# Block 0's first-layer expert outputs computed beside its choice and kept in DRAM, and half of the second table's bf16 stores moved to block 1

## The chip, the cores and the metric

The kernel runs on the 8 cores of one Trainium2 chip. Each core computes one of the 8 batch elements with the same program, and the cores share nothing. The time is that of the slowest core, in microseconds (us) on the device. A core has five engines with a program each: TensorE (PE, matrix products), VectorE (DVE), ScalarE (ACT), GpSimd (POOL, here only an issuer of DMAs that change the data type) and SyncE (SP, an issuer of plain DMAs). They meet at semaphores only. All of a core's DMAs run on its 16 DMA engines.

## The reference, cut to what matters

After a mixer (recurrence and attention) every token goes through a retrieval over 16384 one-neuron experts:

```
q = (xt @ w_pq).reshape(N, PEER_HEADS, PEER_QDIM)
s1 = einsum('nhc,kc->nhk', q[..., :half], peer_k1); s2 = ... q[..., half:], peer_k2
t1, i1 = top_k(s1, 16); t2, i2 = top_k(s2, 16)
top_s, top_pos = top_k(t1[..., :, None] + t2[..., None, :], 16)      # per head
ids = ...; g = softmax(top_s)
act = gelu(einsum('td,thkd->thk', xb, peer_u[idb])) * gb
y = einsum('thk,thkd->td', act, peer_v[idb])
```

A per-layer embedding (PLE) and a last norm follow.

## The kernel before

The kernel does not gather experts. It computes every expert for every token and multiplies by a gate matrix that is zero except at the chosen ones. Its stages are: a norm (phase 1), the recurrence (2), attention (3), the output projection with the second norm (4, tiles of 128 rows), and then one long stretch of numbered slots, g = -66 to 275, that all five engines walk through in program order (`for g in range(FIRST, LAST)` in each program). A phase ends at a barrier of all engines.

In the slots the 2048 tokens are four blocks of 512. The 128 x 128 experts are 128 rows of 128, taken two at a time: step z = 64 b + k handles rows 2k and 2k+1 for block b.

- `hidden(z, i2)` (line 822, PE): 8 products of 128x512 for each half i2, `uT` (normed tokens) with `ut` (first table), into banks 0 and 1. It waits for the DMA of `ut` (3 buffers) and for the gelu of step z-1 (`s_hg`), which frees the banks.
- `gelu(z)` (line 1092, ACT) writes `hg`; `gated(z)` (line 1411, DVE) multiplies it with the gates `gld` into `act`.
- `expert_out(u, tt, i0)` (line 835, PE): four slots later, 16 products per slot with `vt` (second table, groups u of 8 rows, 2 buffers); `add_rows` (line 1425, DVE) adds them up.
- The choice of block c runs 64 slots ahead of its experts, so that of block 0 has slots -66 to -5 to itself. With o = g - 64(c-1): `query` and `key_scores` on PE (lines 767, 777) for o up to 14, `rank_halves` on DVE for o = 0 to 15, then four tiles of `choose_pairs`, `places`, `chosen_keys`, `chosen_gates` (8 slots each), `choice_transposes` on PE, 32 `onehots(n)` on DVE (lines 1398 to 1401, slots o = 25 to 58) and, one slot after each, `gate_matrix(n, v)` in quarters v = 0 to 3 (line 797, PE), which `gate_copy` (line 1069, ACT) takes out of banks 4 and 5 into `gstage`. `onehots(n)` waits until gate matrix n-2 has been issued.
- In a slot PE's order is: half 0 of `hidden`, quarter 0 of the choice, half 1, quarter 1, half of `expert_out`, quarter 2, the other half, quarter 3. ACT's order is quarter 0, gelu, quarters 1 to 3.

Both expert tables come as f32. The first is cast into DRAM (`u_bf`) by 32 DMAs of `cast_tables` (line 503, two 32 KB pieces of output per DMA engine): 12 in phase 2, 15 in attention, 5 issued from slot -50 on. The second is loaded as f32 with a cast in block 0 (`vt<-peer_v`, line 546), and each of its 16 groups is stored as bf16 (`store_v_bf`, line 438, SP), from which blocks 1 to 3 load it. Each `wq` (line 529) is 128 columns of the query weights, also cast on the way. POOL issues, in its program's order, `wq`, `vt`, `ut` and the casts; SP issues rows, gates and the stores. A DMA issuer waits for its semaphores in order, and what stands behind waits with it.

Of the kernel before, what the change touches and what calls it, by code (L numbers as in the profile page):

```python
# [67 lines left out]
def build(nc):  # L68
# [32 lines left out]
    v_d = nc.dram_tensor("v_rows", [T, 512], BF16, kind="Internal").ap()  # L101
    gate_d = nc.dram_tensor("gates", [64, 128, 4096], BF16, kind="Internal").ap()
# [115 lines left out]
    hg = [A.alloc(f"hg{j}", [128, 2, 512], BF16) for j in range(2)]  # L218
# [88 lines left out]
    s_yst = [sem(f"rows_with_experts_stored{j}") for j in range(NYA)]  # L307
    s_hps, s_hg, s_gm = sem("hidden_full"), sem("hidden_gelu"), sem("hidden_gated")
# [57 lines left out]
    def sync_program(e):  # L366
# [69 lines left out]
        def store_v_bf(u):  # L436
            e.wait_ge(s_vt[u % 2], 16 * (u // 2 + 1))
            e.dma_start(out=vb_d[u * GI:(u + 1) * GI].rearrange("i p d -> p i d"), in_=vt[u % 2][:]).then_inc(s_vbf[u % 2], 16)
# [59 lines left out]
    def pool_program(e):  # L498
# [18 lines left out]
        for bc in range(15):  # L517
# [4 lines left out]
        phase_end(e, 3)  # L522
        phase_end(e, 4)
# [16 lines left out]
        def load_v(u):  # L540
# [33 lines left out]
    def tensor_program(e):  # L574
# [325 lines left out]
    def scalar_program(e):  # L900
# [683 lines left out]
```

## Time and profile before

| | us |
|---|---|
| median of 3 runs | 3291.66 |
| the 3 runs | 3282.47 to 3298.6 |
| profiled execution | 3321.04 |
| its span on core 1, the slowest | 3319.5 |
| spans of the 8 cores | 3261.5 to 3319.5 |
| PE busy | 2646.4 (80%) |
| DVE busy | 2013.6 (61%) |
| DMA, mean over the span | 175 GB/s |

The profile is of core 1. Phase 4 stands at 629 to 741 us, the slots before g = 0 at 741 to 1085, those of block 0 at 1085 to 1662, of block 1 at 1662 to 2196, of block 2 at 2196 to 2717, of block 3 behind it. PE is the engine that works in nearly all of the time from 1085 on, and is mostly idle in the slots before, where DVE works. A busy time of a stretch says what an engine did there. What ended the stretch is read from the waits and from the order of the rows.

### The profile page before, as it was taken

How to read it: one execution, taken by the hardware profiler on the slowest of the kernel's cores; microseconds unless marked ns; L12 is line 12 of the kernel's file. 1: busy time of each engine (PE TensorE's matmuls, PEld its weight loads, DVE VectorE, ACT ScalarE, POOL GpSimd, SP SyncE). 2: the span in 40 equal slices, each digit the busy share in tenths (PEclk: the TensorE clock that was granted, in tenths of full speed). 3: DMA queues.
4: the chain of work that ended last, by engine and by line, in shares of the span. 5: the costliest groups of instructions: out<-in, count | busy, mean ns of one | idle time of the engine just before them, and what ended most of it. 6: DMA issues, size and time to landing. Idle time of an engine off the chain costs nothing.

```text
span 3319.5 us, 46791 instructions; the slowest of 8 cores (3261.5 to 3319.5 us)
## 1 busy us (share of the span) xinstructions
PE 2646.4 (80%) x14992; PEld 1293.2 (39%) x14992; DVE 2013.6 (61%) x4894; ACT 1205.6 (36%) x1671; POOL 339.9 (10%) x460
## 2 busy tenths in 40 slices
PE   1534787555234998889899999999999998999995
PEld 1211333222122443444445444545444443444442
DVE  2453565435999676777367789746799732333333
ACT  3552555331134222333222244422144423555454
POOL 1000000001000211000111111111111110111110
PEclk9867887797655999989999999999999998999997
DMA  9941655449712999999997576687567687656642
GB/s 166 109 52 44 132 120 111 124 135 139 92 77 102 212 210 230 246 234 231 241 250 168 188 239 205 234 219 191 168 213 220 218 217 234 203 184 209 190 158 84
DMA packets 350703, 580.80 MB, mean 175 GB/s; under 512 B 94464, under 2 KB 231296, under 8 KB 341120
## 3 DMA queue, kind: packets, MB, share of 16 engines
q0 software_dynamic: 169568, 330.07, 44.2%
q1 hardware_dynamic: 180896, 247.74, 24.6%
q8 instruction: 127, 2.08, 0.3%
q14 instruction: 112, 0.92, 0.1%
HBM read 544.99 MB, written 161.48 MB: 213 GB/s over the span
## 4 chain that ended last, share of the span: by engine, by line
PE 60%; DVE 15%; DMA 15%; issue 6%; ACT 4%; DVEq 1%; ACTq 0%; SPq 0%; POOL 0%; POOLq 0%
PE psall L822 22%; PE psall L835 21%; DMA ut<-u_bf 6%; DMA gates<-gstage 3%; PE psall L767 3%; DMA wq<-peer_wq 2%; PE psall L797 2%; PE psall L872 2%; PE psall L749 2%; DMA xin<-x 2%; DVE ohB L1398 2%; PE psall L777 1%; DVE att_den L1231 1%; DVE ohB L1401 1%; DVE tk_eq L1373 1%
## 5 line engine op out<-in xcount | busy, mean ns | idle before, releaser
L822 PE MATMUL psall<-uT,ut 128*128 128x512 bf16 x4096 | 969.1, 385 | 54.3 <-DMA ut<-u_bf 53.4
L835 PE MATMUL psall<-vt,act 128*128 128x512 bf16 x4096 | 950.8, 380 | 0.0
L822 PEld LDWEIGHTS psall<-uT,ut 128*128 128x128 bf16 x4096 | 395.9, 99 | 497.6 <-issue 82.3
L835 PEld LDWEIGHTS psall<-vt,act 128*128 128x128 bf16 x4096 | 392.5, 98 | 437.9 <-issue 4.1
L1425 DVE TENSOR_TENSOR yacc<-yacc,psall 128x1024 f32<-128x1024 f32 x256 | 312.1, 1219 | 299.4 <-PE psall L835 299.4
L1069 ACT CAST gstage<-psall 128x512 bf16<-128x512 f32 x512 | 292.1, 586 | 508.7 <-PE psall L797 448.9
L1092 ACT ACTIVATE hg<-psall 128x1024 bf16<-128x1024 f32 x256 | 262.2, 1024 | 500.4 <-PE psall L822 499.7
L1411 DVE TENSOR_TENSOR act<-hg,gld 128x1024 bf16<-128x1024 bf16 x256 | 176.0, 687 | 347.5 <-ACT hg L1092 343.6
L537 POOL DMA_DIRECT2D ut<-u_bf x256 | 181.8, 711 | 1732.5 <-PE psall L822 1712.0
L797 PE MATMUL psall<-ohA,ohB 128*128 128x128 bf16 x2048 | 217.4, 239 | 157.9 <-DVE ohB L1401 128.6
L797 PEld LDWEIGHTS psall<-ohA,ohB 128*128 128x128 bf16 x2048 | 164.6, 106 | 273.5 <-issue 188.7
L767 PE MATMUL psall<-uT,wq 128*128 128x512 bf16 x512 | 131.0, 402 | 41.5 <-DMA wq<-peer_wq 41.2
L1225 DVE TENSOR_TENSOR tS<-psall,bias_sb 128x1024 f32<-128x1024 f32 (+2 forms) x76 | 89.4, 1192 | 119.2 <-PE psall L664 52.2
L1398 DVE TENSOR_TENSOR ohB<-tripT,iota_pair 128x2048 bf16<-128x2048 bf16 x128 | 155.8, 1217 | 5.9 <-DVE trip L1381 3.1
L1401 DVE TENSOR_TENSOR ohB<-ohB,tripT 128x2048 bf16<-128x2048 bf16 x128 | 156.0, 1219 | 0.0
L1399 DVE TENSOR_TENSOR ohA<-tripT,iota_pair 128x2048 bf16<-128x2048 bf16 x128 | 156.0, 1219 | 0.0
L1092 ACT ACT_TABLE_LOAD x59 | 75.7, 1283 | 154.8 <-PE psall L822 154.8
L997 ACT ACTIVATE pT<-tS 128x1024 bf16<-128x1024 f32 (+2 forms) x76 | 79.2, 1045 | 127.4 <-DVE tS L1225 127.1
L582 PE MATMUL psall<-identb,nt_xs 128*128 128x128 bf16 x256 | 27.5, 273 | 113.3 <-DVE nt_xs L1160 108.2
L529 POOL DMA_DIRECT2D wq<-peer_wq x64 | 57.1, 893 | 586.1 <-PE psall L767 423.6
L1049 ACT COPY sc<-psall 128x512 f32<-128x512 f32 x64 | 37.5, 586 | 199.7 <-PE psall L777 197.5
L1043 ACT COPY qTt<-psall 128x512 f32<-128x512 f32 x64 | 37.5, 586 | 176.5 <-PE psall L767 176.5
(172 smaller groups left out, 2678.7 us busy)
## 6 DMA issues: line engine op xcount, KB each, us to landing
ut<-u_bf POOLq DMA_DIRECT2D x256, 512.0 KB, 6.0
vt<-v_bf POOLq DMA_DIRECT2D x48, 2048.0 KB, 11.9
gates<-gstage SPq DMA_DIRECT2D x64, 1024.0 KB, 5.3
gld<-gates SPq DMA_DIRECT2D x64, 1024.0 KB, 10.2
u_bf<-peer_ut POOLq DMA_DIRECT2D x32, 1024.0 KB, 13.2
vt<-peer_v POOLq DMA_DIRECT2D x16, 2048.0 KB, 27.7
v_bf<-vt SPq DMA_DIRECT2D x16, 2048.0 KB, 18.5
wq<-peer_wq POOLq DMA_DIRECT2D x64, 256.0 KB, 9.4
```

Of the source, the lines that this page charges most:

```text
L537: e.dma_start(out=ut[z % NUT][:].rearrange("p i k e -> p i (k e)"), in_=ub_d[i1:i1 + 2].rearrange("i p x -> p i x")).then_inc(s_ut[z % NUT ...
L767: ins = e.matmul(bank(4), lhsT=wq[m % NWQ][:, k, :], rhs=uT[:, k, b * 512:(b + 1) * 512], start=(k == 0), stop=(k == 7))
L797: ins = e.matmul(bank(4 + w % 2)[:, t % 4 * 128:(t % 4 + 1) * 128], lhsT=ohB[n % 2][:, t // 2, :, t % 2], rhs=ohA[n % 2][:, t // 2, :, t % ...
L822: ins = e.matmul(bank(i2), lhsT=ut[z % NUT][:, i2, k, :], rhs=uT[:, k, b * 512:(b + 1) * 512], start=(k == 0), stop=(k == 7))
L835: ins = e.matmul(bank(2 + 4 * (tt % 2) + hf), lhsT=act[u % 2][:, i, tt * 128:(tt + 1) * 128], rhs=vt[u % 2][:, i, hf * 512:(hf + 1) * 512] ...
L1069: e.copy(out=gstage[k % 2][:, :, t0:t0 + 4], in_=bank(4 + w % 2).rearrange("p (t i) -> p i t", t=4)).then_inc(s_Gev, 1)
L1092: e.activation(out=hg[z % 2][:], in_=bank_pair(0), func=AF.Gelu_apprx_tanh).then_inc(s_hg, 1)
L1398: dv.step(e.tensor_tensor(out=ohB[n % 2][:], in0=of(1), in1=keys, op=ALU.is_equal))
L1399: dv.step(e.tensor_tensor(out=ohA[n % 2][:], in0=of(0), in1=keys, op=ALU.is_equal))
L1401: e.tensor_tensor(out=ohB[n % 2][:], in0=ohB[n % 2][:], in1=of(2), op=ALU.mult).then_inc(s_oh, 1)
L1411: e.tensor_tensor(out=act[u % 2][:, 2 * pr:2 * pr + 2, :].rearrange("p i (c t) -> p i c t", c=16), in0=hg[z % 2][:].rearrange("p i (c t) - ...
L1425: e.tensor_tensor(out=ya[:], in0=ya[:], in1=psall[:, 1024 + 2048 * (tt % 2):2048 + 2048 * (tt % 2)], op=ALU.add).then_inc(s_yev, 1)
```

## The change

The 64 steps `hidden(z)` and `gelu(z)` of block 0 go from slots 0 to 63 to slots -66 to -3 (`hidden_of`), beside the block's choice. Each result (256 KB) is stored to DRAM by SP (`store_hidden`) and loaded back two slots before it is used (`load_hidden`); `hg` has 3 buffers instead of 2, and `gated(z)` of block 0 waits for the load. With them go the 64 loads of `ut`. The first two loads of `vt` go from the head of the slots to slots -24 and -12. Of the bf16 stores of the second table, the odd groups' go to block 1, so that block 1 loads the odd groups as f32 once more. The five last casts of the first table go from slots -50 to -10 to attention (one, ahead of the load of `wo`) and to the start of phase 4 (four).

```
+    NH0 = 4 * NU
+    def hidden_of(g):
+        if FIRST <= g < FIRST + NH0:
+            yield g - FIRST
+        elif NH0 <= g < 16 * NU:
+            yield g
...
+        def store_hidden(z):
+            e.wait_ge(s_hg, z + 1)
+            e.dma_start(out=hid_d[z], in_=hg[z % NHG][:].rearrange("p i t -> p (i t)")).then_inc(s_hst[z % NHG], 16)
+        def load_hidden(z):
+            e.wait_ge(s_hst[z % NHG], 16 * len(range(z % NHG, NH0, NHG)))
+            if z >= NHG:
+                e.wait_ge(s_gm, z - NHG + 1)
+            e.dma_start(out=hg[z % NHG][:].rearrange("p i t -> p (i t)"), in_=hid_d[z]).then_inc(s_hld[z % NHG], 16)
...
+            for z in hidden_of(g):
+                if z < NH0:
+                    store_hidden(z)
+            if 0 <= g + NHG - 1 < NH0:
+                load_hidden(g + NHG - 1)
...
-            if 0 <= g < 64 and g % 4 == 2:
+            if 0 <= g < 128 and g % 4 == 2 and g // 4 % 2 == g // 64:
                 store_v_bf(g // 4)
...
-        for bc in range(15):
+        for bc in range(16):
             e.wait_ge(s_S, first_unit(bc))
             cast_tables(12 + bc, 13 + bc)
...
         phase_end(e, 3)
+        cast_tables(28, 32)
         phase_end(e, 4)
...
+            src = peer_v_d if u < NU * (1 + u % 2) else vb_d
...
-        load_v(0)
-        load_v(1)
...
-            if g >= 0 and g + NUT < 16 * NU:
-                load_u(g + NUT)
+            for z in hidden_of(g):
+                if z + NUT < 16 * NU:
+                    load_u(z + NUT)
+            if g in (-24, -12):
+                load_v((g + 24) // 12)
...
-            if -50 <= g < 0 and g % 10 == 0:
-                cast_tables(32 + g // 10, 33 + g // 10)
...
-                if 0 <= g < 16 * NU:
-                    hidden(g, i2)
+                for z in hidden_of(g):
+                    hidden(z, i2)
...
-            if z >= 2:
-                e.wait_ge(s_gm, z - 1)
+            if z >= NH0:
+                e.wait_ge(s_gm, z - NHG + 1)
+            elif z >= NHG:
+                e.wait_ge(s_hst[z % NHG], 16 * (z // NHG))
...
-            e.wait_ge(s_hg, z + 1)
+            if z < NH0:
+                e.wait_ge(s_hld[z % NHG], 16 * (z // NHG + 1))
+            else:
+                e.wait_ge(s_hg, z + 1)
```

POOL's issues from the last part of attention to the first slots, before: `u_bf<-peer_ut` are the casts (27 so far), `wo` the output weights of phase 4.

```order
L503 DMA u_bf<-peer_ut 32x16384 x27
L521 DMA wo_106<-w_out 128x8x1024
L529 DMA wq_73_115<-peer_wq 128x8x128
L529 DMA wq_74_116<-peer_wq 128x8x128
L529 DMA wq_75_117<-peer_wq 128x8x128
L546 DMA vt_113_155<-peer_v 128x8x1024
L546 DMA vt_114_156<-peer_v 128x8x1024
L537 DMA ut_110_152<-u_bf 128x2x1024
L537 DMA ut_111_153<-u_bf 128x2x1024
L537 DMA ut_112_154<-u_bf 128x2x1024
L529 DMA wq_73_115<-peer_wq 128x8x128
```

and now, the same place:

```order
L534 DMA u_bf<-peer_ut 32x16384 x28
L552 DMA wo_106<-w_out 128x8x1024
L534 DMA u_bf<-peer_ut 32x16384 x4
L561 DMA wq_73_115<-peer_wq 128x8x128
L561 DMA wq_74_116<-peer_wq 128x8x128
L561 DMA wq_75_117<-peer_wq 128x8x128
L569 DMA ut_110_152<-u_bf 128x2x1024
L569 DMA ut_111_153<-u_bf 128x2x1024
L569 DMA ut_112_154<-u_bf 128x2x1024
L569 DMA ut_110_152<-u_bf 128x2x1024
L561 DMA wq_73_115<-peer_wq 128x8x128
```

A cast moved ahead of `wo`, four casts now stand right behind the barrier at which phase 4 begins, the two `vt` loads are gone from here, and a load of `ut` precedes each later `wq`.

PE in the first slots, before: L767 is a query, L777 its key scores.

```order
L767 MATMUL psall<-uT_48,wq_73_115 128x512 x8
L777 MATMUL psall<-kTs_118,qTt_121 128x128 x4
L767 MATMUL psall<-uT_48,wq_74_116 128x512 x8
L777 MATMUL psall<-kTs_118,qTt_121 128x128 x4
L767 MATMUL psall<-uT_48,wq_75_117 128x512 x8
```

and now, where L857 is `hidden`, L802 the query, L812 the key scores:

```order
L857 MATMUL psall<-uT_48,ut_110_152 128x512 x16
L802 MATMUL psall<-uT_48,wq_73_115 128x512 x8
L857 MATMUL psall<-uT_48,ut_111_153 128x512 x8
L812 MATMUL psall<-kTs_118,qTt_121 128x128 x4
L857 MATMUL psall<-uT_48,ut_111_153 128x512 x8
L802 MATMUL psall<-uT_48,wq_74_116 128x512 x8
```

The first query now stands behind the first `hidden`, which needs `ut`, and each slot has 16 products of 128x512 more.

SP from slot -4 to the first slots of block 0, before: L456 loads gates, L438 stores the second table.

```order
L456 DMA gld_115_157<-gates 128x16x256
L456 DMA gld_116_158<-gates 128x16x256
L438 DMA v_bf<-vt_113_155 128x8x1024
L456 DMA gld_115_157<-gates 128x16x256
L438 DMA v_bf<-vt_114_156 128x8x1024
```

and now (L458 stores, L464 loads the first-layer results, L454 stores the second table):

```order
L458 DMA hidden<-hg_117_159 128x1024
L464 DMA hg_117_159<-hidden 128x1024
L464 DMA hg_118_160<-hidden 128x1024
L464 DMA hg_119_161<-hidden 128x1024
L482 DMA gld_116_158<-gates 128x16x256
L464 DMA hg_117_159<-hidden 128x1024
L464 DMA hg_118_160<-hidden 128x1024
L454 DMA v_bf<-vt_113_155 128x8x1024
L464 DMA hg_119_161<-hidden 128x1024
```

Between two loads of gates stand four loads of `hg` now, and a load of `hg` stands behind each store of the second table.

## Rows read from the trace of the kernel before

**Rows 1.** The page: busy share of the DMA engines, 40 slices of 83 us.

```profile
DMA  9941655449712999999997576687567687656642
```

**Rows 2.** Stretches: length, busy us (PE, PEld, DVE, ACT, POOL), clock, DMA share, GB/s.

```profile
629.00:741.00 112.00, 70.94 (x384) 33.66 (x384) 44.09 (x65) 37.83 (x64) 0.00 (x0) 0.93 0.44 155
741.00:856.00 115.00, 54.77 (x256) 29.93 (x256) 69.88 (x477) 18.75 (x32) 23.02 (x29) 0.75 0.91 132
856.00:1085.00 229.00, 74.69 (x548) 50.69 (x549) 206.69 (x524) 74.14 (x139) 0.93 (x1) 0.51 0.34 92
1085.00:1662.00 577.00, 521.74 (x2766) 255.38 (x2764) 386.64 (x1119) 169.36 (x242) 73.29 (x95) 0.96 1.01 229
1662.00:2196.00 534.00, 520.26 (x2838) 259.24 (x2839) 391.45 (x1128) 168.68 (x240) 73.99 (x96) 0.99 0.74 213
```

**Rows 3.** Waits, 1085 to 1662 us: who for whom, us, times, longest.

```profile
PE psall L822 <- DMA ut<-u_bf: 31.1, 10, 4.8
```

**Rows 4.** DMA issues, 600 to 1085 us: count, size, median us to landing.

```profile
u_bf<-peer_ut POOLq DMA_DIRECT2D x5, 1024.0 KB, 28.3
```

**Rows 5.** DMA queues, 431.5 to 435.9 us, a cast beside loads: packets, MB, share.

```profile
q0 software_dynamic: 16, 0.52, 55.5%
q1 hardware_dynamic: 16, 0.07, 4.2%
```

**Rows 6.** Timeline of DVE: the first addition of phase 4, idle before it.

```profile
635.55 1.28 DVE L1271 TENSOR_TENSOR xrow<-xrow,psall 128x512 f32<-128x512 f32 x2 [6.18 <-PE psall L749]
```

**Rows 7.** DMA issues at 743.3 us: the third `wq` of the slots.

```profile
wq<-peer_wq POOLq DMA_DIRECT2D x1, 256.0 KB, 15.6
```

**Rows 8.** DMA queues, 2350 to 2700 us: q0 has `ut` and `vt<-v_bf`, q1 gates.

```profile
q0 software_dynamic: 12604, 47.96, 40.8%
q1 hardware_dynamic: 23917, 27.76, 25.1%
```

**Rows 9.** Timeline of PE: the fourth query of the slots.

```profile
792.61 3.57 PE L767 MATMUL psall<-uT,wq 128*128 128x512 bf16 x8 [25.53 <-DMA wq<-peer_wq]
```

**Rows 10.** Timeline of PE, start of slots 1 and 2 of block 0.

```profile
1092.19 1.89 PE L822 MATMUL psall<-uT,ut 128*128 128x512 bf16 x8 [0.82 <-ACT hg L1092]
...
1098.26 1.89 PE L822 MATMUL psall<-uT,ut 128*128 128x512 bf16 x8
```

**Rows 11.** Timeline of PE in a slot of block 1 with a gate matrix.

```profile
1886.16 1.89 PE L822 MATMUL psall<-uT,ut 128*128 128x512 bf16 x8
1887.89 0.39 PE L797 MATMUL psall<-ohA,ohB 128*128 128x128 bf16 x4
...
1889.85 0.39 PE L797 MATMUL psall<-ohA,ohB 128*128 128x128 bf16 x4
```

**Rows 12.** Timeline of ACT in the same slot.

```profile
1890.16 1.02 ACT L1092 ACTIVATE hg<-psall 128x1024 bf16<-128x1024 f32 x1 [1.20 <-PE psall L822]
1891.08 0.58 ACT L1069 CAST gstage<-psall 128x512 bf16<-128x512 f32 x1
```

**Rows 13.** Timeline of DVE: one-hots of slots o = 25 and 50.

```profile
894.25 1.21 DVE L1398 TENSOR_TENSOR ohB<-tripT,iota_pair 128x2048 bf16<-128x2048 bf16 x1
...
1049.76 1.22 DVE L1398 TENSOR_TENSOR ohB<-tripT,iota_pair 128x2048 bf16<-128x2048 bf16 x1
```

**Rows 14.** Timeline of PE: the query of slot -2.

```profile
1077.93 3.54 PE L767 MATMUL psall<-uT,wq 128*128 128x512 bf16 x8 [0.34 <-ACT gstage L1069]
```

**Rows 15.** DMA queue, 800 to 845 us: only `wq` in it.

```profile
q0 software_dynamic: 11718, 2.95, 69.5%
```

**Rows 16.** DMA queue, 1250 to 1257 us: a store of the second table.

```profile
q1 hardware_dynamic: 895, 1.83, 78.7%
```

**Rows 17.** DMA queue, 759 to 784 us: only `vt<-peer_v` in it.

```profile
q0 software_dynamic: 2006, 4.19, 107.2%
```

**Rows 18.** DMA issues, 1085 to 1662 us, columns as in rows 4.

```profile
v_bf<-vt SPq DMA_DIRECT2D x16, 2048.0 KB, 18.5
...
vt<-peer_v POOLq DMA_DIRECT2D x14, 2048.0 KB, 26.9
```

More of the change, by code:

```diff
@@ L101, in build @@
     v_d = nc.dram_tensor("v_rows", [T, 512], BF16, kind="Internal").ap()
+    hid_d = nc.dram_tensor("hidden0", [64, 128, D], BF16, kind="Internal").ap()
     gate_d = nc.dram_tensor("gates", [64, 128, 4096], BF16, kind="Internal").ap()
@@ L217, in build @@
     gld = [A.alloc(f"gld{j}", [128, 16, GI, 32], BF16) for j in range(2)]
-    hg = [A.alloc(f"hg{j}", [128, 2, 512], BF16) for j in range(2)]
+    NHG = 3
+    hg = [A.alloc(f"hg{j}", [128, 2, 512], BF16) for j in range(NHG)]
     act = [A.alloc(f"act{j}", [128, GI, 512], BF16) for j in range(2)]
@@ L307, in build @@
     s_yst = [sem(f"rows_with_experts_stored{j}") for j in range(NYA)]
+    s_hst = [sem(f"hidden_stored{j}") for j in range(NHG)]
+    s_hld = [sem(f"hidden_landed{j}") for j in range(NHG)]
     s_hps, s_hg, s_gm = sem("hidden_full"), sem("hidden_gelu"), sem("hidden_gated")
@@ L436, in store_v_bf @@
         def store_v_bf(u):
+            i1 = GI * (u % NU)
             e.wait_ge(s_vt[u % 2], 16 * (u // 2 + 1))
-            e.dma_start(out=vb_d[u * GI:(u + 1) * GI].rearrange("i p d -> p i d"), in_=vt[u % 2][:]).then_inc(s_vbf[u % 2], 16)
+            e.dma_start(out=vb_d[i1:i1 + GI].rearrange("i p d -> p i d"), in_=vt[u % 2][:]).then_inc(s_vbf[u % 2], 16)
+        def store_hidden(z):
[6 more added lines that the diff above has]
+            e.dma_start(out=hg[z % NHG][:].rearrange("p i t -> p (i t)"), in_=hid_d[z]).then_inc(s_hld[z % NHG], 16)
         def load_rows(i):
@@ L543, in load_v @@
                 e.wait_ge(s_yps, 4 * (u - 1))
-            if 2 <= u < NU + 2:
-                e.wait_ge(s_vbf[u % 2], 16 * (u // 2))
-            e.dma_start(out=vt[u % 2][:], in_=(peer_v_d if u < NU else vb_d)[i1:i1 + GI].rearrange("i p d -> p i d")).then_inc(s_vt[u % 2], 16)
+            if u % 2 == 0 and 2 <= u <= NU:
+                e.wait_ge(s_vbf[0], 16 * (u // 2))
+            if u % 2 == 1 and NU + 3 <= u <= 2 * NU + 1:
+                e.wait_ge(s_vbf[1], 16 * ((u - NU - 1) // 2))
+            src = peer_v_d if u < NU * (1 + u % 2) else vb_d
+            e.dma_start(out=vt[u % 2][:], in_=src[i1:i1 + GI].rearrange("i p d -> p i d")).then_inc(s_vt[u % 2], 16)
         for m in range(NWQ):
             load_wq(m)
-        load_v(0)
-        load_v(1)
         for z in range(NUT):
@@ L1089, in gelu @@
             e.wait_ge(s_hps, z + 1)
-            if z >= 2:
-                e.wait_ge(s_gm, z - 1)
-            e.activation(out=hg[z % 2][:], in_=bank_pair(0), func=AF.Gelu_apprx_tanh).then_inc(s_hg, 1)
+            if z >= NH0:
+                e.wait_ge(s_gm, z - NHG + 1)
+            elif z >= NHG:
+                e.wait_ge(s_hst[z % NHG], 16 * (z // NHG))
+            e.activation(out=hg[z % NHG][:], in_=bank_pair(0), func=AF.Gelu_apprx_tanh).then_inc(s_hg, 1)
         def ple_squares(i):
@@ L1131, in scalar_program @@
             choice_quarter(g, 0)
-            if 0 <= g < 16 * NU:
-                gelu(g)
+            for z in hidden_of(g):
+                gelu(z)
             for i in ple_tiles(g, 2):
@@ L1409, in gated @@
                     e.wait_ge(s_yps, 4 * (u - 1))
-            e.wait_ge(s_hg, z + 1)
+            if z < NH0:
+                e.wait_ge(s_hld[z % NHG], 16 * (z // NHG + 1))
+            else:
+                e.wait_ge(s_hg, z + 1)
             e.tensor_tensor(out=act[u % 2][:, 2 * pr:2 * pr + 2, :].rearrange("p i (c t) -> p i c t", c=16),
-                            in0=hg[z % 2][:].rearrange("p i (c t) -> p i c t", c=16),
+                            in0=hg[z % NHG][:].rearrange("p i (c t) -> p i c t", c=16),
                             in1=gld[u % 2][:, :, 2 * pr:2 * pr + 2, :].rearrange("p c i t -> p i c t"),
```

## The prediction

> **What bounds the kernel now.** I read the DMA line of the page first, then the stretches, then the timelines at their seams. Of 40 slices of the page, eight in a row from 1079 us on stand at 9 tenths of DMA [rows 1]: that is block 0, 577 us long with DMA at 1.01 [rows 2], and the first slots of block 1. In block 1 the same PE work takes 534 us, 520 of them busy, with DMA at 0.74 [rows 2]. There the DMA engines set the time, and the 31 us that PE waits for `ut` are how it shows [rows 3]. In the slots before g = 0 PE has 75 us of work in 229 and DVE 207 [rows 2]: DVE sets the pace and PE has room. Phase 4 is a chain over 16 tiles, with DMA at 0.44 [rows 2]. The change touches all four, so I cost them in order of time, and each as the moment at which the next stage can begin.
>
> **Phase 4: four casts in front of the rows.** Five casts issued together landed one after the other, the third 28.3 us after its issue: 9.4 us each [rows 4]. Four take 38 us and now start at the barrier, at 630 us, with the loads of the gains and of the first rows (`xrow`), which SP issues there. What do these do beside casts? While one cast's second pieces were being served, q0 (the casts) had 16 packets of 32 KB and q1 (SP) 16 of 4 KB, one of each per DMA engine, though SP had issued a load of 8 packets per engine before [rows 5]. So an SP packet passes per cast piece, every 4.7 us. The gains and the first `xrow` need 16 packets per engine. Some 4 pass before the first piece starts and 8 between the pieces, so the first rows are whole only when the casts end, about 669 us, and the first addition, at 635.6 before [rows 6], comes at 670.5: **+35**. The chain from there on is the old one, tile by tile, and wins nothing back. Bounds: +2 (rows pass unhindered) and +38 (nothing passes until the end). I take 35, since rows 5 is the same pair of queues. The Trainium skill ("DMA: Bandwidth & Descriptors", Queues, rings and completion order) says that each DMA engine alternates between rings and drains a whole packet of some 9 to 17 descriptors before it switches. By that, the 8 pieces of a row load would pass in one turn, and the delay would be far smaller; it is rival 2 below. In rows 5 one piece passed per turn. The cast moved ahead of `wo` in attention delays that load by some 20 us, which its lead hides (I put it at nothing; 10 us if attention ended sooner).
>
> **Slots -66 to -1.** The first `hidden` now stands ahead of the first query and needs `ut`, queued behind three `wq`. The third landed 15.6 us after its issue at 743.2, so at 758.9 [rows 7]; a `ut` costs 1.6 us of all DMA engines (2.98 us per MB, [rows 8]), so PE starts at 760.5. The stop of 25.5 us at the fourth query goes [rows 9], since no `vt` stands ahead any more. From there PE counts:
> - slot -66: 16 products and a query, 5.2 us, and 3.4 more at the low clock after the pause: 8.6;
> - 15 slots with `hidden`, key scores and query. Slots 1 and 2 of block 0 have just this on PE, 6.07 us apart [rows 10]: 91;
> - slot -50, without a query: 5.8;
> - 9 slots with `hidden` alone: 3.46 us of issue, then the gelu must free the banks, 0.31 + 1.02 and some 0.15 back [rows 11, 12], so 4.9: 44.
> That is 910; transposes and copies bring DVE's first one-hots to 913, from 894 [rows 13]: +19. From there to slot o = 50 DVE takes 155.5 us for 26 slots [rows 13], 6.0 each. PE's slot with a gate matrix: second quarter at 3.69, gelu from 4.00 to 5.02, behind it on ACT the copy of quarter 1 from 4.92 to 5.50 [rows 11, 12]. Quarter 3 waits for that copy, so it ends at 5.9. Since one-hots may run up to two slots ahead, and both averages are near 6, DVE keeps its pace here (0 lost; 15 if each slot took the slower of the two). Then PE is the slower: behind the one-hots of slot 50 it is 7.8 us late, 8 slots of 5.9 with gates follow where DVE would need 3.6, and two of 4.9: 3.5 + 7.8 + 47 + 10 = 68 us from 1049.8 to the query of slot -2, instead of 28 [rows 13, 14]: +40. The two `vt` loads hold `ut` back 1 to 2 us each: +1. Sum: **+60**. Bounds 45 and 80: a slot needs 2.78 (`wq`, [rows 15]) + 1.6 + 0.9 us of DMA of its first 6.07, and a queue at 87% can hold PE up. The granted clock of 0.51 here, the 1.2 GHz level nearly throughout, should give way to the upper one, as phase 4 had 0.93 with PE busy 63% of its time [rows 2].
>
> **Block 0.** PE loses 242 us of work, DVE none: 387 us. DMA, in us of all 16 engines, had 577 x 1.01 = 583 [rows 2]. Gone: 64 `ut` at 1.6 (100) and 8 stores at 2.1 MB x 3.0 = 6.3 ([rows 16]: 1.83 MB in 5.5 us), 50. New: 62 loads of `hg` of 0.26 MB, at q1's 3.2 us per MB [rows 8] to 3.7: 0.9 each, 56. That leaves 489 us. The 14 f32 loads of the second table stay, 13.4 us each ([rows 17]: 2 in 26.8), the largest item. DMA still exceeds DVE by 100 us, so it remains the bound, at a share of 1.0: 489 instead of 577, **-88**. Bounds -60 (share 0.95) and -170 (DVE alone, 405).
>
> **Block 1.** 8 groups come as f32, +7.2 us each (13.4 against 2.1 MB x 2.98 = 6.2), and 8 stores of 6.3 are new: 534 x 0.74 = 395 becomes 503 us, a share of 0.94. PE stays the bound, with waits as in block 0 before, where a share of 1.01 cost 31 us for `ut` [rows 3] over 14 f32 loads, 2.2 each. For 8: **+12**, taking the fuller first slots in. Bounds 0 and 35. Blocks 2 and 3 keep their rows.
>
> **Sum:** 35 + 60 - 88 + 12 = **+19**. The profiled execution of 3321.0 would become 3340; it lies 0.9% above the median, to which I apply the same difference: 3291.7 + 19 = **3311 us**.
>
> **Rivals.**
> 1. Block 0 is bound by its 64 slots of DVE (387 us busy, 405 with gaps) and not by DMA: -172 in place of -88, total -65, 3227. For it: a DMA share is a sum of packet times, which may contain waiting. Against it: `vt` costs the same alone [rows 17] as the share in block 0 needs. 10%.
> 2. The rows of phase 4 pass the casts, at 8 packets a turn: +5 in place of +35, total -11, 3281. Here the skill's rule stands against rows 5. 17%.
> 3. Slower still: in block 0 a load of `hg` stands behind each store of the second table on SP, which waits for `vt`. With landings as now, 26.9 + 18.5 us [rows 18], plus 2, the load made in slot 4u+3 lands 47 us after slot 4u begins and is needed at slot 4u+5. At 7.6 us a slot that is 9 late for each even group, 7 times, 63 us, some of it inside waits that the DMA bound makes anyway: +50, 3361. It decides once the two landings exceed 5 slots, 38 us. Against it: q0 no longer has `ut` beside them, so that the store should take nearer 8 than 18.5. 15%.
> 4. Forecast: 58%, and with its parts' bounds about a third of that lies within 0.5% of no change.
>
> **How the numbers follow.** 0.5% (16 us) is about what a measurement of this kernel can tell from no change. Faster by more than that: rival 1, a part of rival 2 and a little of the forecast, 0.19. Within: the rest of rival 2 and a third of the forecast, 0.32. Slower: 0.49. The range leaves out rival 1 and the top of rival 3: 3262 (the low bounds of two parts) to 3352.
>
> **What would show it.** In the new profile: DVE's first addition of phase 4 some 40 us behind the barrier, and not 6 (phase 4 about 147 us long and not 112); PE's slots with gate matrix about 5.9 us apart near the end of the first choice, and granted clock near 1 there; the slots before g = 0 about 404 us long and not 344; block 0 near 489 us at a DMA share of 1.0, with DVE's `gated` waiting for `hg` or `gld`; block 1 near 546 us at 0.94. A DMA share well under 0.95 in block 0 together with a length of 490 or more would speak for rival 3, and one under 0.9 with a length near 405 for rival 1.

## The result, and the profile after

| | median us | lowest to highest | runs |
|---|---|---|---|
| kernel before | 3290.39 | 3282.47 to 3298.60 | 4 |
| changed kernel | 3327.32 | 3324.96 to 3329.69 | 4 |

The ratio is 1.0112, 95% interval 1.0085 to 1.0139: the change makes the kernel slower, by 37 us (28 to 46 by the interval). Runs in which the cores of a die showed a lower granted clock, and ran some per cent longer, are left out of every time and ratio here.

The page of the changed kernel, 40 slices, has a long stretch of 8s and 9s of DMA where [rows 1] had eight 9s:

```profile
PE   1534777355976677566799999999999998999995
DMA  9941665756857789899999899997576777666642
```

It now holds PE digits of 5 to 7: block 0 has lost its `hidden` products and is still full of transfers. The stretches on this core, as in [rows 2] (length; busy us of PE, PEld, DVE, ACT and POOL; granted clock; DMA share; GB/s), are phase 4, the slots before g = 0 in two parts, block 0 and block 1:

```profile
627.00:771.00 144.00, 71.84 (x384) 33.59 (x384) 43.56 (x64) 36.82 (x63) 1.96 (x4) 0.85 0.62 150
771.00:890.00 119.00, 94.07 (x484) 50.28 (x484) 66.44 (x446) 34.54 (x46) 28.99 (x36) 0.89 0.86 170
890.00:1196.00 306.00, 218.78 (x1322) 110.64 (x1322) 211.31 (x551) 132.37 (x195) 36.81 (x51) 0.94 0.68 195
1196.00:1684.00 488.00, 336.44 (x1796) 168.58 (x1795) 384.47 (x1134) 99.21 (x175) 29.27 (x34) 0.87 0.98 214
1684.00:2208.00 524.00, 513.96 (x2824) 256.91 (x2823) 391.68 (x1131) 168.80 (x241) 73.53 (x96) 1.00 0.94 238
```

**Phase 4.** DVE's first three pairs of additions (start, length, in brackets the idle time before them):

```profile
635.49 1.28 DVE L1308 TENSOR_TENSOR xrow<-xrow,psall 128x512 f32<-128x512 f32 x2 [8.91 <-DMA xrow<-x]
666.08 1.29 DVE L1308 TENSOR_TENSOR xrow<-xrow,psall 128x512 f32<-128x512 f32 x2 [29.30 <-DMA xrow<-x]
676.39 1.28 DVE L1308 TENSOR_TENSOR xrow<-xrow,psall 128x512 f32<-128x512 f32 x2 [7.56 <-DMA xrow<-x]
```

The first comes where it came before [rows 6]; the second waits 29.3 us for its rows. Between 637 and 666 us the two DMA queues (packets, MB, share) show why:

```profile
q0 software_dynamic: 142, 3.08, 94.1%
q1 hardware_dynamic: 141, 0.51, 7.9%
```

The two queues take turns packet by packet for 29 us. By their sizes in the trace, q0's 142 are 94 pieces of 32 KB of the casts and 48 packets of 4 bytes, 16 for each of the three casts that landed in this time; q1's 141 are 125 pieces of 4 KB and 16 packets of 4 bytes. The second `xrow` landed at 665.9 us, right behind the third cast (665.7).

**The slots before g = 0.** PE's own waits for `ut` (us in all, times, longest), and in the timeline of PE the slots about the second of them:

```profile
PE psall L857 <- DMA ut<-u_bf: 43.0, 3, 24.1
```

```profile
1066.91 0.39 PE L832 MATMUL psall<-ohA,ohB 128*128 128x128 bf16 x4 [1.34 <-ACT gstage L1104]
...
1076.74 3.57 PE L857 MATMUL psall<-uT,ut 128*128 128x512 bf16 x8 [9.44 <-DMA ut<-u_bf]
1080.10 0.63 PE L832 MATMUL psall<-ohA,ohB 128*128 128x128 bf16 x4
1080.53 2.56 PE L857 MATMUL psall<-uT,ut 128*128 128x512 bf16 x8
...
1085.13 1.89 PE L857 MATMUL psall<-uT,ut 128*128 128x512 bf16 x8
...
1091.00 1.89 PE L857 MATMUL psall<-uT,ut 128*128 128x512 bf16 x8
...
1096.87 3.40 PE L857 MATMUL psall<-uT,ut 128*128 128x512 bf16 x15
```

The first wait, 24.1 us, is that for the first `ut` behind the three `wq`. The other two, 9.4 us each, are those behind the two `vt` loads at slots -24 and -12. (Over the 8 cores the first of these two is 6.5 to 9.7 us.) After the wait shown, the granted clock is 0.50 from 1076 to 1080 us, the 1.2 GHz level, 0.69 to 1083 us and 1.00 from 1085 on, and PE needs 3.57 and 2.56 us for products that take 1.89 a slot later. The `vt` load that it waited behind was issued at 1048.2 us:

```profile
vt<-peer_v POOLq DMA_DIRECT2D x1, 2048.0 KB, 27.0
```

The `ut` that PE waits for was issued behind it at 1053.6, on the same queue, and landed at 1076.5, 1.3 us after the `vt`. Undisturbed slots with a gate matrix are 5.87 us apart.

**Block 0**, waits and DMA issues (count, size, median us to landing):

```profile
DVE act L1451 <- DMA hg<-hidden: 70.6, 12, 16.1
...
PE psall L870 <- DVE act L1451: 36.6, 6, 20.6
...
PE psall L870 <- DMA vt<-peer_v: 11.9, 1, 11.9
```

```profile
vt<-peer_v POOLq DMA_DIRECT2D x14, 2048.0 KB, 23.5
gld<-gates SPq DMA_DIRECT2D x17, 1024.0 KB, 21.1
hg<-hidden SPq DMA_DIRECT2D x64, 256.0 KB, 10.3
v_bf<-vt SPq DMA_DIRECT2D x8, 2048.0 KB, 16.2
```

DVE waits for `hg`, and PE for DVE. SP, which issues the `hg` loads, itself waits for the landings of `vt` before it stores them, but little (the first line is of this kernel, the second of block 0 in the kernel before):

```profile
SPq L453 <- DMA vt<-peer_v: 16.9, 7, 4.3
SPq L437 <- DMA vt<-peer_v: 199.8, 13, 33.1
```

In block 1 PE waits 3.0 us for `ut`, where block 0 of the kernel before waited 31.1 [rows 3]:

```profile
PE psall L857 <- DMA ut<-u_bf: 3.0, 2, 1.9
```

**By stage.** Each number below is the median over the 8 cores of one profiled execution. Phase 4 runs from the first output-projection product to its last transposes; the choice from there to the query of slot -2; block 0 to the gelu of z = 64; block 1 to that of z = 128; blocks 2 and 3 to the last gelu. The last column is how long the whole took. "Control" is a second profiled execution of the kernel before. The experiments are told below.

| kernel | attention ends | phase 4 | choice | block 0 | block 1 | blocks 2, 3 | end |
|---|---|---|---|---|---|---|---|
| before | 629.7 | 109.8 | 338.3 | 574.4 | 525.2 | 1031.1 | 3296.5 |
| control | 627.1 | 110.1 | 336.9 | 565.8 | 523.5 | 1029.7 | 3282.2 |
| changed | 625.2 | 140.9 | 418.0 | 481.8 | 524.0 | 1028.5 | 3306.2 |
| e1_casts | 657.7 | 109.8 | 416.4 | 483.7 | 530.8 | 1031.4 | 3315.5 |
| e2_vlate | 625.5 | 144.1 | 399.2 | 513.6 | 530.4 | 1029.5 | 3333.7 |
| e3_nostore | 627.9 | 144.1 | 417.4 | 455.7 | 538.9 | 1047.3 | 3318.7 |
| e5_casts2 | 627.8 | 109.8 | 420.9 | 485.5 | 526.6 | 1030.5 | 3290.6 |
| e4_fix | 628.9 | 109.8 | 398.2 | 484.3 | 525.6 | 1030.4 | 3263.0 |
| e6_split_alone | 628.6 | 109.8 | 336.8 | 539.2 | 526.3 | 1029.8 | 3261.8 |
| e7_stores_b0 | 630.6 | 140.8 | 421.5 | 513.1 | 535.3 | 1026.9 | 3344.9 |
| e8_later | 630.0 | 141.2 | 417.7 | 473.9 | 538.7 | 1029.5 | 3319.2 |
| e9_nohid | 629.3 | 142.7 | 420.1 | 441.5 | 531.0 | 1030.7 | 3284.1 |
| e10_forty | 626.3 | 109.8 | 365.8 | 497.2 | 524.2 | 1030.0 | 3239.1 |

Against the first row the stages give 31 + 80 - 93 - 1 = +17, against the control 31 + 81 - 84 + 0 = +28. Against the first row the ends differ by 10 only, since attention ended 4.5 us earlier and blocks 2 and 3 were 2.6 us shorter; against the control the ends differ by 24. The slowest cores, which make the time, differ by 4 and by 29. The seam between blocks 0 and 1 is soft: in most of the variants some cores show block 1 at 523 us and others at 535 or more, with a shorter block 0. Where that matters I take both blocks together.

The experiments below ran in three later series, with the kernel before run beside them each time; its medians there were 3309 to 3313 us, some 20 above the 3290 of the table. So they are compared by their ratio to it, or by stages. The changed kernel was not timed again beside them. Where a ratio has no interval, one or two executions stand behind it.

### The profile page after: what moved, and what is told of

Its sections match the earlier page's. It is cut to its first block, busy times and chain, and to the rows that moved or that the text cites. A ratio compares the mean times of both kernels' runs of the same rounds, so it can differ in the third digit from the quotient of the medians.

```text
span 3323.4 us, 47109 instructions; the slowest of 8 cores (3277.6 to 3323.4 us)
## 1 busy us (share of the span) xinstructions
PE 2631.8 (79%) x14992; PEld 1281.3 (39%) x14992; DVE 2010.5 (60%) x4894; ACT 1207.0 (36%) x1672; POOL 339.7 (10%) x460
## 4 chain that ended last, share of the span: by engine, by line
PE 60%; DMA 14%; DVE 13%; issue 6%; ACT 5%; DVEq 1%; SPq 0%; ACTq 0%; POOL 0%; POOLq 0%
PE psall L857 25%; PE psall L870 20%; DMA ut<-u_bf 4%; PE psall L802 3%; PE psall L832 3%; DMA hg<-hidden 3%; PE psall L907 2%; DMA xin<-x 2%; DMA xrow<-x 1%; PE psall L784 1%; PE psall L812 1%; DMA gates<-gstage 1%; DVE ohB L1435 1%; DVE att_den L1268 1%; DVE yacc L1465 1%
## 5 line engine op out<-in xcount | busy, mean ns | idle before, releaser
L857 PE MATMUL psall<-uT,ut 128*128 128x512 bf16 x4096 | 961.9, 382 | 84.4 <-DMA ut<-u_bf 62.5
L870 PE MATMUL psall<-vt,act 128*128 128x512 bf16 x4096 | 975.9, 387 | 56.8 <-DVE act L1451 36.6
L857 PEld LDWEIGHTS psall<-uT,ut 128*128 128x128 bf16 x4096 | 393.0, 98 | 525.2 <-issue 108.9
L832 PE MATMUL psall<-ohA,ohB 128*128 128x128 bf16 x2048 | 195.0, 222 | 138.8 <-DVE ohB L1438 76.4
L832 PEld LDWEIGHTS psall<-ohA,ohB 128*128 128x128 bf16 x2048 | 151.7, 99 | 246.1 <-issue 165.3
L802 PE MATMUL psall<-uT,wq 128*128 128x512 bf16 x512 | 124.2, 386 | 7.1 <-DMA wq<-peer_wq 7.1
L1323 DVE MAX8 tk_m<-sc 128x8 f32<-128x128 f32 x256 | 55.6, 280 | 77.2 <-ACT sc L1084 77.2
```

What stands on the lines that cost most here:

```text
L802: ins = e.matmul(bank(4), lhsT=wq[m % NWQ][:, k, :], rhs=uT[:, k, b * 512:(b + 1) * 512], start=(k == 0), stop=(k == 7))
L832: ins = e.matmul(bank(4 + w % 2)[:, t % 4 * 128:(t % 4 + 1) * 128], lhsT=ohB[n % 2][:, t // 2, :, t % 2], rhs=ohA[n % 2][:, t // 2, :, t % ...
L857: ins = e.matmul(bank(i2), lhsT=ut[z % NUT][:, i2, k, :], rhs=uT[:, k, b * 512:(b + 1) * 512], start=(k == 0), stop=(k == 7))
L870: ins = e.matmul(bank(2 + 4 * (tt % 2) + hf), lhsT=act[u % 2][:, i, tt * 128:(tt + 1) * 128], rhs=vt[u % 2][:, i, hf * 512:(hf + 1) * 512] ...
```

## The experiments

**c0_before: how much one profiled execution says.** The kernel before, unchanged.

> The kernel before, once more, for a second trace. The profiled execution of before (3321 us) lay 0.9% above its other runs, that of after (3325) did not. If that first trace was slow somewhere of its own, this one is near 3290 and the stage that differs from the first trace says where: my guess is block 0, where the cores press on the DMA engines hardest (577 us in the first trace, perhaps 560 here). If profiling costs before 0.9% every time, it is near 3320 again, with all stages as in the first trace.

Measured: 3295.87 us, where other executions of this kernel beside it took 3298.5 to 3314.6. All stages agree with the first profile within 3 us but for block 0, 565.8 against 574.4. So 9 us of block 0's length are what two executions of one kernel can differ by, and differences of a few us between single profiles say nothing.

**e1_casts: the four casts of phase 4 put into attention, as pairs.**

```
         for bc in range(16):
             e.wait_ge(s_S, first_unit(bc))
-            cast_tables(12 + bc, 13 + bc)
+            cast_tables(12 + bc + min(max(bc - 8, 0), 4), 13 + bc + min(max(bc - 7, 0), 4))
...
-        cast_tables(28, 32)
```

> The changed kernel with its four casts of phase 4 moved into attention, one more in each of the attention units bc = 8 to 11; nothing else differs. Theory (an SP packet passes once per 32 KB cast piece, so that the second and third rows of phase 4 wait for the casts' end): phase 4 falls from 133 us between its first addition and its last transposes to the 104 us of before, attention grows by 0 to 8 us, and the kernel takes 22 to 30 us less than the changed one (3299). Rival (phase 4 is longer since wo lands later or since all DMAs of the chip are slower): phase 4 keeps some 130 us, the time stays near 3327.

Measured: phase 4 is back at 109.8 us, but attention ends 32 us later, and the time, 3346 and 3341 us, a ratio of 1.010, is no better. The waits of DVE in attention (400 to 661 us):

```profile
DVE tS L1261 <- DMA bias_sb<-biasT: 36.3, 3, 27.6
```

and those of the next kernel, whose casts come one at a time (400 to 636 us):

```profile
DVE tS L1261 <- DMA bias_sb<-biasT: 1.6, 1, 1.6
```

Two casts in a row hold SP's loads of the attention bias as four hold the rows of phase 4. Attention was expected to grow by 0 to 8 us: I had put the casts where they hit another load.

**e5_casts2: the same four casts put into phase 2.**

```
-        cast_tables(0, 12)
+        cast_tables(0, 16)
         phase_end(e, 2)
         for bc in range(16):
             e.wait_ge(s_S, first_unit(bc))
-            cast_tables(12 + bc, 13 + bc)
+            cast_tables(16 + bc, 17 + bc)
...
-        cast_tables(28, 32)
```

> The changed kernel, with the four casts that open phase 4 put into phase 2, so that the sixteen of attention follow one after each unit as before and none is left for phase 4. Theory (the casts, and nothing else, made phase 4 30 us longer, because the rows that the first additions need stood behind them): phase 4 back to 104.0 us from the first addition to its last transposes (132.9 in the changed kernel), attention no longer (its first out-projection product at 628 to 632 us, phase 2 grows by at most a few us), the rest as in the changed kernel, so 30 us less than it: a ratio of 1.000 to 1.004 to the kernel before. Rival (this much casting costs its transfer time wherever it lies, as when two casts were issued in a row in attention): attention or phase 2 grows by 20 to 30 us and the ratio stays at 1.009 to 1.013.

Measured: ratio 1.0007 (0.9965 to 1.0048), phase 4 109.8, attention as before, all else unchanged. The first additions wait no longer than before [rows 6]:

```profile
642.00 1.28 DVE L1307 TENSOR_TENSOR xrow<-xrow,psall 128x512 f32<-128x512 f32 x2 [6.66 <-DMA xrow<-x]
643.50 0.69 DVE L1307 TENSOR_TENSOR xrow<-xrow,psall 128x512 f32<-128x512 f32 x1 [0.22 <-DMA xrow<-x]
```

So phase 4's 31 us are the place of four casts, and in phase 2 they cost nothing that shows.

**e2_vlate: the first two `vt` loads moved to slots -2 and -1.**

```
-            if g in (-24, -12):
-                load_v((g + 24) // 12)
+            if g in (-2, -1):
+                load_v(g + 2)
```

> The changed kernel with the first two loads of the second table at slots -2 and -1 instead of -24 and -12, behind the last loads of the first table in their queue. Theory (each holds the ut loads behind it, PE waits 9.4 us for ut twice and runs its next products at the low clock): the stretch from the first one-hots to the query of slot -2 falls from 242 to about 220 us, block 0 does not grow by more than 5, the kernel takes 15 to 22 us less (3308). Rival (PE would be late there anyway, and the waits only show it; or expert_out(0) and the store of group 0 now wait for these loads at slot 2 to 4, 20 us): no change or up to 10 us more.

Measured: the choice is 19 us shorter, block 0 is 32 us longer, and the whole is slower still (3351.7 and 3361.9 us, a ratio of 1.014), where 15 to 22 us less were expected. The work was not gone but moved toward the stretch where transfers already set the time. In the choice PE waits for `ut` once only, at the start; in block 0 it waits for `wq` as well:

```profile
PE psall L857 <- DMA ut<-u_bf: 22.6, 1, 22.6
```

```profile
PE psall L802 <- DMA wq<-peer_wq: 41.1, 6, 20.8
```

**e4_fix: e5_casts2, and the two `vt` loads in quarters from slot -40 to -12.**

```
+        def load_v_quarter(u, r):
+            i1 = 2 * r
+            e.dma_start(out=vt[u][:, i1:i1 + 2, :],
+                        in_=peer_v_d[GI * u + i1:GI * u + i1 + 2].rearrange("i p d -> p i d")).then_inc(s_vt[u], 16)
...
-            if g in (-24, -12):
-                load_v((g + 24) // 12)
+            if -40 <= g < -8 and g % 4 == 0:
+                load_v_quarter((g + 40) // 16, (g + 40) // 4 % 4)
```

> The kernel with the casts in phase 2, and besides this the first two loads of the second table's f32 groups (2 MB each, at slots -24 and -12) cut into four loads of 0.5 MB each, one every four slots from slot -40 to -12. Theory (each of the two whole loads holds the first table's tiles behind it, for about 10 us): block 0's choice, from phase 4's end to block 1's first queries, falls from 417 us by 10 to 20 us, block 0's slots stay at 482, the time is 10 to 20 us under that of the kernel with the casts alone moved and 8 to 18 us under the kernel before (ratio 0.994 to 0.998). Rival (the 4 MB have to be moved in any case in a stretch in which transfers fill their share, so the size of a piece does not matter): the choice stays within 5 us of 417.

(The waits for these loads count four increments for each of the two groups.)

Measured: ratio 0.9914 (0.9887 to 0.9942), a little more than the 0.994 to 0.998 expected. The choice falls from 420.9 to 398.2 and block 0 stays at 484. The 9.4-us waits are gone; only the first remains:

```profile
PE psall L861 <- DMA ut<-u_bf: 21.9, 1, 21.9
```

The same bytes, in pieces of 0.5 MB with `ut` between them, hide; as 2 MB each they cost some 11 us (22.7 for the two).

**e3_nostore: no bf16 copy of the second table; all blocks load it as f32.**

```
-            if 0 <= g < 128 and g % 4 == 2 and g // 4 % 2 == g // 64:
-                store_v_bf(g // 4)
...
-            src = peer_v_d if u < NU * (1 + u % 2) else vb_d
+            src = peer_v_d
```

> The changed kernel without any bf16 copy of the second table: every block loads it as f32 with the cast on the way, nothing is stored. Blocks 1 to 3 get 115 us of DMA work more and lose 50 of stores in block 1; block 0 loses 8 stores of 6.3 us, 50 in all. Theory (block 0 is bound by the sum of DMA work, blocks 1 to 3 by PE up to a share near 0.95): block 0 falls from 482 to about 435 us, block 1 at a share of 0.96 stays within 8 us, block 2 and 3 at 0.90 and 0.87 likewise; the kernel takes 30 to 45 us less (3290). Rival A (block 0 was bound by DVE and the waits for hg alone): block 0 keeps 475. Rival B (f32 loads hold up ut in every block as they did in the first choice): blocks 1 to 3 grow by 10 to 30 us each and the kernel is slower.

Measured: ratio 1.0103 (1.0066 to 1.0140). Block 0 is 26 us shorter, where 47 were expected, and block 1 is 15 us longer, which the soft seam may have a part in: blocks 0 and 1 together take 997 against 1006. Blocks 2 and 3 are longer by 19. The gain of 30 to 45 us that was expected did not come; rival B is nearer. Block 0's stretch on the slowest core:

```profile
1206.00:1669.00 463.00, 331.41 (x1788) 167.99 (x1786) 379.94 (x1118) 99.60 (x176) 29.90 (x35) 0.88 0.90 187
```

The DMA share went from 0.98 to 0.90: taking transfers away soon uncovers something else.

**e6_split_alone: the kernel before, with only the odd groups' stores moved to block 1.**

```
-            if 0 <= g < 64 and g % 4 == 2:
+            if 0 <= g < 128 and g % 4 == 2 and g // 4 % 2 == g // 64:
                 store_v_bf(g // 4)
...
-            if 2 <= u < NU + 2:
-                e.wait_ge(s_vbf[u % 2], 16 * (u // 2))
+            if u % 2 == 0 and 2 <= u <= NU:
+                e.wait_ge(s_vbf[0], 16 * (u // 2))
+            if u % 2 == 1 and NU + 3 <= u <= 2 * NU + 1:
+                e.wait_ge(s_vbf[1], 16 * ((u - NU - 1) // 2))
```

> The kernel before with one part of the change alone: the eight odd groups of the second table are stored as bf16 in block 1 instead of block 0, and block 1 loads them as f32. Theory (block 0's slots last as long as their transfers need): block 0 loses 8 stores of 1 MB, by the sum of transfer times 45 to 50 us of its 574; block 1 takes the 8 stores and 8 f32 loads and has room for them, 0 to 5 us; the whole 0.985 to 0.990 of the kernel before. Rival (block 0 has a second bound just below the first, the vector engine or the matmuls, that shows as soon as transfers are fewer): block 0 loses 10 to 30 us. Rival (block 1 has no room): block 1 grows by 15 to 35 us and eats most of the gain.

(Block 1 loads the odd groups as f32. The stores are 2 MB each, as their rows say, not 1; the times expected were those of 2 MB.) Measured: ratio 0.9877 (0.9817 to 0.9936). Block 0 loses 27 us against the control and 35 against the first profile; block 1 grows by 1 to 3. By the ratio this half of the change alone is worth some 40 us (21 to 61 by the interval), by the ends in the table 20 to 35. Blocks 0 and 1 on the slowest core:

```profile
1080.00:1632.00 552.00, 513.14 (x2754) 257.64 (x2808) 390.30 (x1144) 172.39 (x246) 74.25 (x96) 0.97 0.94 218
1632.00:2164.00 532.00, 515.18 (x2775) 258.39 (x2829) 391.30 (x1125) 168.66 (x241) 74.22 (x96) 0.99 0.92 236
```

Block 0 has come near to block 1, where PE is busy nearly throughout. PE's 513 us stand close below, which fits a gain of less than the 45 to 50 us of the sum.

**e7_stores_b0: the other half alone; all 16 stores in block 0.**

```
-            if 0 <= g < 128 and g % 4 == 2 and g // 4 % 2 == g // 64:
+            if 0 <= g < 64 and g % 4 == 2:
                 store_v_bf(g // 4)
```

> The changed kernel with its other part alone: all sixteen bf16 stores of the second table in block 0 as before, block 1 loads them as bf16; the first-layer outputs are still computed beside the choice. Theory (block 0 lasts as its transfers need): block 0 takes 45 to 55 us more than the changed kernel's 482, so 527 to 537, and block 1 stays at 524. Rival from the run with the stores alone moved, where block 0 lost 27 to 35: 509 to 517 here.

Measured: 3380.35 us, a ratio of 1.021, block 0 at 513.1, the middle of the rival's figure. With the soft seam, blocks 0 and 1 together take 1042.5 against 1005.7 (medians of the sum), +37, and the truth lies between the two expectations. Block 0:

```profile
1205.00:1725.00 520.00, 332.78 (x1753) 168.13 (x1784) 380.66 (x1118) 98.99 (x175) 29.53 (x35) 0.85 1.02 224
```

Its sum of transfer times is 520 x 1.02 = 530 us, against 488 x 0.98 = 478 of the changed kernel: +52, as the sum said. The length grew by 31 to 37. The share is no fixed ceiling: it is a sum of packet times, and at 1.02 some of them must lie over one another.

**e8_later: each bf16 store issued two slots later.**

```
-            if 0 <= g < 128 and g % 4 == 2 and g // 4 % 2 == g // 64:
-                store_v_bf(g // 4)
+            if 2 <= g < 130 and g % 4 == 0 and (g - 2) // 4 % 2 == (g - 2) // 64:
+                store_v_bf((g - 2) // 4)
```

> The changed kernel with each bf16 store of the second table issued two slots later, so that SyncE does not wait for the group's landing with the reloads of stored first-layer outputs queued behind it; the transfers are the same in number and size. Theory (block 0 lasts as long as its transfers need, share 0.98): block 0's slots stay at 482 us within 5. Rival (SyncE's wait for the landing holds the reloads, and the vector engine waits for those): block 0 becomes 15 to 40 us shorter and its transfers' share rises no further only if there was room, so a shorter block at the same bytes would show it.

Measured: block 0 473.9, block 1 538.7; together 1014.1 against 1005.7, so nothing is won. DVE still waits 62.1 us for `hg`, and POOL now waits for the stores:

```profile
POOL vt L582 <- DMA v_bf<-vt: 142.8, 5, 34.6
DVE act L1451 <- DMA hg<-hidden: 62.1, 10, 15.6
```

SP no longer waits for `vt` at all here, where it had waited 16.9 us, and DVE's waits for `hg` stay. So SP's place in line behind `vt` is not what makes them. The run is not a clean trade, as POOL's new waits delay the `vt` loads; but with the 16.9 us in the trace of the changed kernel, against the 63 us of lateness that rival 3 of the prediction needed, that rival falls. What is left is that the transfers are full (0.98). Not tested is how much of the 70.6 us more than three `hg` buffers would hide: a load is issued only when DVE has freed its buffer (SP waits 186.2 us for that), two slots ahead, and takes 10.3 us to land.

**e9_nohid: the reload of the 64 stored outputs left out.** The kernel leaves out this part of block 0: the gating multiplies whatever the buffers hold, so its result is wrong and only its time is used.

```
-            if 0 <= g + NHG - 1 < NH0:
-                load_hidden(g + NHG - 1)
...
             if z < NH0:
-                e.wait_ge(s_hld[z % NHG], 16 * (z // NHG + 1))
+                e.wait_ge(s_hg, NH0)
```

> The changed kernel without the reload of the 64 stored outputs; block 0's gating multiplies whatever the three buffers hold, so this part of block 0 is left out, and its transfers fall by 16 MB. Theory (transfers set block 0): by the sum of their times 50 to 56 us less, so 426 to 432 us for block 0's slots. Rival (a second bound stands close below, TensorE's 325 us or the vector engine's 379 us of busy time with their waits for each other): block 0 loses 10 to 35 us. Everything outside block 0 is unchanged.

Measured: block 0 441.5, 40 us less (both blocks together 971.1, 35 less): at or just above the top of the rival's 10 to 35, and short of the 50 to 56 of the sum. Its stretch:

```profile
1201.00:1645.00 444.00, 331.42 (x1791) 167.69 (x1789) 385.86 (x1148) 98.98 (x175) 29.20 (x34) 0.89 0.91 193
```

444 x 0.91 = 404 us of transfers, 74 less than the 478: the reloads weigh more than the 56 us that I gave them, but only half of that shows in the length. DVE, busy 386 of 444 us, is the likely next bound; no run shows it.

**e10_forty: e4_fix, with 44 of the 64 outputs computed ahead, and the quarter loads at slots -20 to -6.**

```
-    NH0 = 4 * NU
+    NH0 = 44
...
-            if -40 <= g < -8 and g % 4 == 0:
-                load_v_quarter((g + 40) // 16, (g + 40) // 4 % 4)
+            if -20 <= g < -4 and g % 2 == 0:
+                load_v_quarter((g + 20) // 8, (g + 20) // 2 % 4)
```

> The kernel with the casts in phase 2 and the table loads in pieces, with only the first 44 of block 0's 64 first-layer outputs computed beside its choice; the last 20 are computed in their own slots of block 0, as before. The choice's last 20 slots, where gate products stand in each slot, are then free of them, and the eight quarter loads stand at slots -20 to -6. Theory (in the gate slots TensorE has no room, and each first-layer output costs its whole time there): from one-hots slot no. 23 to block 1's first queries 34 us as before (66 in the kernel with all 64), the choice some 35 us shorter than its 378, block 0 longer by 20/64 of the 57 us that the 64 are worth there, 18 us; together 15 to 20 us less than with all 64, near 3270 and a ratio of 0.984 to 0.990. Rival (an output costs the same in every slot of the choice): choice 78 x 20/64 = 20 us shorter, block 0 18 longer, no gain.

Measured: ratio 0.9865 (0.9839 to 0.9892). The choice is 32 us shorter than e4_fix's (398.2 to 365.8), and block 0 13 longer. (The quarter loads stand elsewhere too; they cost nothing that shows in either place.) In the last slots of the choice, PE's timeline now reads:

```profile
1085.19 1.07 PE L836 MATMUL psall<-ohA,ohB 128*128 128x128 bf16 x8 [0.39 <-ACT gstage L1108]
1087.39 1.01 PE L836 MATMUL psall<-ohA,ohB 128*128 128x128 bf16 x8 [1.12 <-DVE ohB L1442]
1088.79 1.07 PE L836 MATMUL psall<-ohA,ohB 128*128 128x128 bf16 x8 [0.40 <-ACT gstage L1108]
1091.02 1.01 PE L836 MATMUL psall<-ohA,ohB 128*128 128x128 bf16 x8 [1.16 <-DVE ohB L1442]
```

A slot is 3.6 us there, at DVE's pace, where it was 5.87 with a `hidden` in it. This version beats both kernels. Whether it also beats e6_split_alone (0.9865 against 0.9877) the intervals cannot tell. And e4_fix, with all 64 outputs ahead, the casts and the loads mended, is at 0.9914 no better than e6_split_alone, which moves no output at all: from phase 4 to block 1 the stages take 1518 us in e4_fix, 1512 in e6_split_alone and 1497 here. So the 64 outputs computed ahead gained nothing that shows; e4_fix's gain over the kernel before is no larger than that of the stores.

## Why the prediction was right, and where it was not

The forecast was +19 us and 3311, the measurement +37 and 3327, inside the range and slower as forecast. The 19 itself lies below the interval of 28 to 46: one term, the two `vt` loads, was put far too low, and other errors cancelled. By its steps:

- **Phase 4, +35: measured +31.** The mechanism is shown twice: the queues take turns packet by packet, and without the casts (e5_casts2) the 31 us go. A cast lets three SP packets per DMA engine pass, not two as the prediction had it, since its packet of 4 bytes takes a turn as well. The place was off by one tile. The gains and the first rows passed in the first 8 us, before the casts' pieces filled the queues, where the prediction let only 4 of 16 packets pass before them, and it was the second tile that came at 666. That the two misses left a figure near 35 is in part luck. Rival 2 had the rows pass eight at a turn and cost 5 us; 141 packets against 142 in 29 us speak against it. The Trainium skill ("DMA: Bandwidth & Descriptors", Queues, rings and completion order) says that a whole packet of some 9 to 17 descriptors is drained before the switch. Read as the 8 pieces of a row load in one turn, this does not agree with the trace, where a turn passed one piece of 4 KB.
- **Slots -66 to -1, +60: measured +80. This is the step that was mis-sized.** Its term "the two `vt` loads hold `ut` back 1 to 2 us each: +1" measured 19 (e2_vlate, loads moved out) to 23 (e4_fix, loads in quarters): two waits of up to 9.7 us and a slot at the lower clock behind each. With the loads in quarters the choice is 398.2 us, which is 338.3 + 60, the sum all but without that term. The prediction gives no working for its 1 to 2 us. A `vt` load takes 13.4 us of all DMA engines [rows 17], and a `ut` issued behind it, plain but on the same queue of POOL, lands only after it. PE came to need that `ut` at 1067.3 us, 19 us after the `vt` was issued, so by this estimate 13.4 us would have been covered by the `ut` buffers; but beside the other loads and stores of these slots the `vt` took 27.0 us to land, and that was not. Inside the rest, by e4_fix against before, the first one-hots came 21 us later against the 19 forecast, the tail from slot 50 on was +32 rather than +40, and slots 25 to 50, put at nothing, were 8. The tail was miscounted: the row at 1049.76 us [rows 13] is by the program's `onehot_slot` that of slot 52, not 50, and some two slots of PE were counted too many. That the 8 us there make up for the 8 in the slots put at nothing is luck.
- **Block 0, -88: measured -93, and -84 against the control.** The total was right, its terms were not each right. The stores were put at -50 and moved the length by 27 to 37 both ways (e6_split_alone, e7_stores_b0); the reloads at +56 and moved it by 35 to 40 (e9_nohid). Both were too large by about the same, and they have opposite signs, so the total came right in part by luck. The third term, the 64 loads of `ut` (100 us), was not tested alone. Rival 1, DVE as bound at 405, is excluded: block 0 takes 481.8 at a share of 0.98, and 441.5 even without the reloads.
- **Block 1, +12: measured -1.** PE waits 3.0 us for `ut`, at the share of 0.94 that was forecast. The row it was taken from, a wait of 31.1 us at a share of 1.01, does not scale down by the count of f32 loads: at 0.94 there is room. (By the prediction's own 2.2 us for each of 8 loads it would have been 18, not 12.)
- **Sum and base.** The misses of the terms, -4, +20, -5 and -13, come to -2 in this profile, so the four stages sum to +17 where +19 was forecast; the profiled time became 3325, not 3340. The timed difference is 37. Some of this is the base: the profiled execution of before, 3321.0 us, was 0.9% above the median of its kernel, while the changed kernel's, 3325.0, was its fastest. I took the 0.9% to hold for both. Against the control the stages differ by 28, which is the low end of the timed interval. The rest, up to 9 us, stays open; nothing here splits it further.

## What to carry to other kernels

A large casting DMA is not only its own time: it sits in front of whatever small load is issued beside it, on either queue, so place it where nobody needs rows soon, one at a time, or cut it into pieces with the urgent loads between them; here that turned +37 us into -28. Test the parts of a change one by one: the stores alone gave as much as the mended whole. When a stage is limited by transfers, take a sum of transfer times as an upper bound of what removing some of them gives: here half to seven tenths of it showed in the length. Moving work to another stretch pays at most in slots where the engine has room: with 44 steps moved the ratio was 0.9865, with 64 it was 0.9914, with none (e6_split_alone) 0.9877.

## What the runs showed of the hardware that I had not expected

- With four 1 MB casts and SP's row loads in flight, the queues ran 142 to 141 packets over 29 us, the casts' packets of 4 bytes taking turns like the pieces of 32 KB, so SP got 0.51 MB against 3.08. With two casts in a row DVE waited up to 27.6 us for the attention bias; one at a time, 1.6.
- A load of 2 MB with a cast, 13.4 us of all DMA engines [rows 17], took 27.0 us to land beside the other transfers of the choice, and the 0.5 MB `ut` issued 5.4 us behind it on its queue landed 1.3 us after it.
- After a wait of 9.4 us (mean granted clock 0.57 in its last 9 us, 0.50 in the 4 behind it) PE's next eight products took 3.57 us and the next 2.56, against 1.89, so the wait cost 2.4 us more than its length.
- The DMA share of a stretch filled with transfers was 0.98 with 8 stores and 1.02 with 16: 52 us more of packet times made it 31 us longer (37 for blocks 0 and 1 together).
